# A two-layer decoder step: its linears as one float32 matmul per tile instead of three float32r products

## The edit

Every linear is now one float32 matmul per weight chunk and half, straight from the weight tile as it was loaded and from one float32 activation tile. The splitting of weights and activations goes away on ScalarE, VectorE and GpSimd, and the order of the remaining norm operations stays. The ring has eight weight tiles instead of four, and a tile is freed by the matmuls that used it instead of by its splitting. The 8 late gate tiles of a layer stay in SBUF (`room`); the 16 early ones still go to DRAM and back. The feed-forward's hidden tile is written once, and the tail of the norm's sum of squares is issued at chunk 7 of the second unit instead of chunk 5.

```diff
-RING = 4
+RING = 8
...
         def load_units(e, lo, hi):
             for v in range(lo, min(hi, V_ALL)):
                 if v >= RING:
-                    e.wait_ge(w_ready, v - RING + 1)
+                    e.wait_ge(unit_done, v - RING + 1)
...
-        def split_hi(e, v):
...
-            dst, src = w_hi[:, v % 2, :], w_raw[:, v % RING, :]
-            (e.copy(dst, src) if e is nc.scalar else e.tensor_copy(dst, src)).then_inc(whi_ready, 1)
-
-        def split_lo(e, v):
...
-            e.tensor_tensor(w_lo[:, v % 2, :], w_raw[:, v % RING, :], w_hi[:, v % 2, :].bitcast(F32), ALU.subtract).then_inc(w_ready, 1)
+        def weights(e, v):
+            e.wait_ge(raw_full[v % RING], landed(v))
...
         def unit_pe(e, v, operand, k0=0, kn=KC, first=True, last=True, widths=(HALF, HALF), chunk=None):
-            e.wait_ge(w_ready, v + 1)
+            weights(e, v)
...
-                for n, (w, x) in enumerate(((w_lo, hi), (w_hi, lo), (w_hi, hi))):
-                    at = 0
-                    for h, wd in enumerate(widths):
-                        mm = e.matmul(pg[:, ts, h, 0:wd], w[:, v % 2, wk], x[:, k0 + k, at:at + wd],
-                                      start=first and k == 0 and n == 0, stop=last and k == kn - 1 and n == 2)
-                        at += wd
+                at = 0
+                for h, wd in enumerate(widths):
+                    mm = e.matmul(pg[:, ts, h, 0:wd], w_raw[:, v % RING, wk], operand[:, k0 + k, at:at + wd],
+                                  start=first and k == 0, stop=last and k == kn - 1)
+                    at += wd
...
-            def act_high(self, e, c):
-                e.activation(act_hi[:, c, :], xT[:, c, :], ACT.Copy, scale=self.gain(c)).then_inc(hi_ready, 1)
-            def dve_low(self, e, c):
-                e.wait_ge(hi_ready, KC * self.i + c + 1)
-                e.scalar_tensor_tensor(act_lo[:, c, :], xT[:, c, :], self.gain(c), act_hi[:, c, :].bitcast(F32), ALU.mult, ALU.subtract).then_inc(lo_ready, 1)
+            def act_gain(self, e, c):
+                e.activation(act[:, c, :], xT[:, c, :], ACT.Copy, scale=self.gain(c)).then_inc(act_ready, 1)
...
-        def post_dve(e, N, Y, pre=None):
-            order = "s0 a0 s1 s2 l0 a2 s3 l1 s4 a4 l2 s5 l3 s6 a6 l4 s7 l5 l6 l7"
+        def post_dve(e, N, Y):
+            for what in "s0 a0 s1 s2 a2 s3 s4 a4 s5 s6 a6 s7".split():
...
                 def late_slot(u):
-                    return w_raw[:, (vl + u) % RING, 0:TOK]
+                    return room[:, u, :]
-                def spill_late(e, u):
-                    e.wait_ge(late_read, 2 * u + 2)
-                    e.dma_start(gate_dram.ap()[EARLY + u], late_slot(u)).then_inc(late_out[u % 2], 16)
...
```

More of the change, by code:

```diff
@@ L156, in build @@
         xT = sb(stack, "xT", [P, KC, TOK])
-        act_hi = sb(stack, "act_hi", [P, KC, TOK], F32R)
-        act_lo_at = (nc.sbuf_base + 31) // 32 * 32
-        act_lo = sb(stack, "act_lo", [P, KC, TOK], F32R)
+        act = sb(stack, "act", [P, KC, TOK])
+        room_at = (nc.sbuf_base + 31) // 32 * 32
+        room = sb(stack, "room", [P, KC, TOK])
         w_raw = sb(stack, "w_raw", [P, RING, KC * P])
-        w_hi_at = (nc.sbuf_base + 31) // 32 * 32
-        w_hi = sb(stack, "w_hi", [P, 2, KC * P], F32R)
-        w_lo = sb(stack, "w_lo", [P, 2, KC * P], F32R)
         ident = sb(stack, "ident", [P, P])
@@ L189, in build @@
         sq_ready, sq_used, ms_ready, rstd_ready = (sem(n) for n in ("sq_ready", "sq_used", "ms_ready", "rstd_ready"))
-        bc_ready, t_ready, hi_ready, op_hi, op_lo = (sem(n) for n in ("bc_ready", "t_ready", "hi_ready", "op_hi", "op_lo"))
+        bc_ready, t_ready, act_ready = (sem(n) for n in ("bc_ready", "t_ready", "act_ready"))
         ended = [sem("even_ended"), sem("odd_ended")]
-        lo_ready = sem("lo_ready")
         C = {k: nc.inline_tensor(v, "c_" + k) for k, v in shape_constants().items()}
@@ L417, in post_then_pre_act @@
                 post.ended_chunk(e, c)
-                pre.act_high(e, c)
+                pre.act_gain(e, c)
                 pre.act_square(e, c, xT[:, c, :])
-        def post_dve(e, N, Y, pre=None):
-            order = "s0 a0 s1 s2 l0 a2 s3 l1 s4 a4 l2 s5 l3 s6 a6 l4 s7 l5 l6 l7"
-            for what in order.split():
+        def post_dve(e, N, Y):
+            for what in "s0 a0 s1 s2 a2 s3 s4 a4 s5 s6 a6 s7".split():
                 c = int(what[1])
@@ L427, in post_dve @@
                     N.dve_scaled(e, c, Y[:, c, :])
-                elif what[0] == "a":
+                else:
                     N.end_post(e, c)
-                elif pre is not None:
-                    pre.dve_low(e, c)
         def post_pool(e, N, pre=None):
@@ L504, in _ @@
                 if L == 0:
-                    split_hi(e, 0)
-                    split_hi(e, 1)
                     for c in range(KC):
-                        N.act_high(e, c)
+                        N.act_gain(e, c)
                         N.act_square(e, c, xT[:, c, :])
[L510 to L513, removed]
                 e.wait_ge(ng_sc, 1)
@@ L518, in _ @@
             def _(e):
[L519 to L523, removed]
                 N.dve_mean(e)
@@ L544, in _ @@
                 for u in range(U_MG):
-                    unit_pe(e, v0 + u, (act_hi, act_lo), chunk=N.low_chunk if u == 0 else late_tail(N) if u == 1 else None)
+                    unit_pe(e, v0 + u, act, chunk=N.act_chunk if u == 0 else late_tail(N) if u == 1 else None)
                     if u == 1:
                         N.pe_spread(e)
-                e.wait_ge(ng_r, 1)
+                e.wait_ge(ng_l, 16)
                 for k in range(KC):
[L550 to L554, removed]
+                    for h in range(2):
+                        mm = e.matmul(pa[h][:, 0:HALF], ng_raw[:, k * P:(k + 1) * P], act[:, k, h * HALF:(h + 1) * HALF],
+                                      start=k == 0, stop=k == KC - 1)
                 mm.then_inc(ng_mm, 1)
@@ L566, in build @@
         cmem = at("cmem", [P, NB, 2, 2 * XH * XD], F32, offset=layer_base)
-        mix_sems = [tuple(sem(f"{n}{i}") for n in ("w1l", "w2l", "w2z", "ng_l", "ng_h", "ng_r", "ng_mm", "ng_th", "ng_sc")) for i in range(DEPTH)]
+        mix_sems = [tuple(sem(f"{n}{i}") for n in ("w1l", "w2l", "w2z", "ng_l", "ng_mm", "ng_th", "ng_sc")) for i in range(DEPTH)]
         def layer_buffers(L):
@@ L1095, in gate @@
                             for k in range(4 * late, 4 * late + 4):
[L1096 to L1099, removed]
+                                mm = e.matmul(pg[:, 1, h, 0:HALF], w_raw[:, v % RING, k * P:(k + 1) * P], act[:, k, h * HALF:(h + 1) * HALF],
+                                              start=k == 0, stop=k == KC - 1)
                             if part == 1:
@@ L1475, in late_gate @@
                             for k in range(4 * late, 4 * late + 4):
-                                wk = slice(k * P, (k + 1) * P)
-                                for m, (w, x) in enumerate(((w_lo, act_hi), (w_hi, act_lo), (w_hi, act_hi))):
-                                    mm = e.matmul(pg[:, 1, h, 0:HALF], w[:, v % 2, wk], x[:, k, h * HALF:(h + 1) * HALF],
-                                                  start=k == 0 and m == 0, stop=k == KC - 1 and m == 2)
+                                mm = e.matmul(pg[:, 1, h, 0:HALF], w_raw[:, v % RING, k * P:(k + 1) * P], act[:, k, h * HALF:(h + 1) * HALF],
+                                              start=k == 0, stop=k == KC - 1)
                             if part == 1:
@@ L1627, in _ @@
                     def _(e):
-                        for u in range(LATE - 1):
-                            split_hi(e, vl + u + 2)
                         e.wait_ge(msc, 1)
@@ L1844, in _ @@
                                 late_take((m + 3) // 2, (m + 3) % 2)
-                            if m % 2 == 0 and m // 2 + 3 <= LATE:
-                                split_lo(e, vl + m // 2 + 3)
                             q = m // 4 - 1
@@ L1890, in build @@
                 v0 = L * U_END
-                c0 = L * CONV_END
-                merged, mem_in, mem_scaled, g_done, g_tanh = (sem(n) for n in ("merged", "mem_in", "mem_scaled", "g_done", "g_tanh"))
+                merged, mem_in, mem_scaled, g_done, g_tanh, wo_ready = (sem(n) for n in ("merged", "mem_in", "mem_scaled", "g_done", "g_tanh", "wo_ready"))
                 g_in = [sem(f"g_in{m}") for m in range(KC)]
@@ L1903, in merge @@
                     e.wait_ge(unit_done, v + 1)
-                    g = [G[:, m + KC * i, :] for i in range(3)]
+                    g = [G[:, m, :], G[:, KC + m, :], room[:, m, :]]
                     e.scalar_tensor_tensor(halves(g[0]), halves(g[0]), 1.0, out_tile(v), ALU.add, ALU.mult).then_inc(evacuated(v), 1)
@@ L1919, in out_pe @@
                     for k in range(KC):
-                        wk = slice(k * P, (k + 1) * P)
-                        if m == 0:
```

(96 more changed lines are left out.)

115 lines of the change are left out of this document (22 added, 93 removed).

## The program it belongs to

```python
def mixer_block(h, lp, rel_bias, past):
    z = h @ lp['w_in']                       # 1024 -> 5644
    q, kv, ng, a, c, mg = jnp.split(z, SPLITS, axis=-1)
    ...                                      # sparse attention, two convolutions
    gm = jax.nn.sigmoid(mg.reshape(B, T, 3, D_MODEL))
    merged = (gm[:, :, 0] * (o_nsa @ lp['w_nsa_out'])
              + gm[:, :, 1] * ((a_b * y_a) @ lp['w_a_out'])
              + gm[:, :, 2] * (y_c @ lp['w_c_out']))
    return merged @ lp['w_o'], ...

def decoder_layer(x, mem_kv, past, lp, rel_bias):
    mix, st = mixer_block(rms_norm(x, g[0]), lp, rel_bias, past)
    x = x + rms_norm(mix, g[1])
    x = x + rms_norm(cross_attention(rms_norm(x, g[2]), mem_kv, lp['w_xq'], lp['w_xo']), g[3])
    x = x + rms_norm(swiglu(rms_norm(x, g[4]), lp['w_ffn_in'], lp['w_ffn_out']), g[5])   # 1024 -> 2 x 2816 -> 1024
```

## Baseline

| | before |
|---|---|
| time, median of 3 runs | 3365.21 us |
| span of the profiled execution | 3360.0 us |
| TensorE busy, matmuls (PE) | 2919.6 us, 87% |
| TensorE weight loads (PEld) | 2660.8 us, 79% |
| VectorE (DVE) | 1625.1 us, 48% |
| ScalarE (ACT) | 947.1 us, 28% |
| GpSimd (POOL) | 182.0 us, 5% |
| instructions PE / DVE / ACT | 20048 / 3350 / 2039 |
| moved by DMA | 321.50 MB, 96 GB/s |

### Its profile

One profiled execution on the slowest core, in us unless ns is written; L12 is line 12 of the kernel. 1 busy time (PEld: TensorE's weight loads), 2 busy tenths in 40 slices (PEclk: granted clock), 3 DMA queues, 4 the chain that ended last, 5 costly groups with the idle time before them and its releaser, 6 DMA issues. The chain is left out here.

```text
span 3360.0 us, 51672 instructions
## 1 busy us (share of the span) xinstructions
PE 2919.6 (87%) x20048; PEld 2660.8 (79%) x20048; DVE 1625.1 (48%) x3350; ACT 947.1 (28%) x2039; POOL 182.0 (5%) x132
## 2 busy tenths in 40 slices
PE   5989997988797698999989899799887967799997
PEld 3977776877597697999988777678766967799997
DVE  4344556767464315554243455477674442445523
ACT  2123334630033123222222233365002321322221
POOL 1000000000002002000020000000000120200001
PEclk8978998997698767999989799899877976699998
DMA  5331115534252302333332211355243340123331
GB/s 158 103 114 54 57 45 172 181 112 103 54 176 69 126 23 62 92 95 89 95 83 80 101 54 62 97 182 180 74 101 109 110 144 13 51 73 91 93 93 55
DMA packets 491015, 321.50 MB, mean 96 GB/s; under 512 B 112214, under 2 KB 464796, under 8 KB 490244
## 3 DMA queue, kind: packets, MB, share of 16 engines
q1 hardware_dynamic: 456212, 310.32, 30.5%
q10 hardware_dynamic: 34560, 7.88, 1.1%
HBM read 294.63 MB, written 32.33 MB: 97 GB/s over the span
## 5 line engine op out<-in xcount | busy, mean ns | idle before, releaser
L281 DVE TENSOR_TENSOR w_lo<-w_raw,w_hi 128x1024 fp32r<-128x1024 f32 x296 | 368.6, 1246 | 502.4 <-ACT w_hi L274 502.3
L309 PE MATMUL pg<-act_hi,w_lo 128*128 128x260 f32 x2304 | 483.3, 292 | 72.1 <-DVE act_lo L400 46.5
L309 PE MATMUL pg<-act_hi,w_hi 128*128 128x260 f32 x2304 | 477.1, 290 | 0.0
L309 PE MATMUL pg<-act_lo,w_hi 128*128 128x260 f32 x2304 | 477.1, 290 | 0.0
L309 PEld LDWEIGHTS pg<-act_hi,w_lo 128*128 128x128 f32 x2304 | 367.5, 195 | 81.1 <-DVE w_lo L281 36.7
L274 ACT CAST w_hi<-w_raw 128x1024 fp32r<-128x1024 f32 x282 | 294.2, 1044 | 425.0 <-PE pg L309 349.3
L309 PEld LDWEIGHTS pg<-act_hi,w_hi 128*128 128x128 f32 x2304 | 369.0, 196 | 0.0
L309 PEld LDWEIGHTS pg<-act_lo,w_hi 128*128 128x128 f32 x2304 | 368.3, 196 | 0.0
L1344 DVE COPY pair<-pg 64x256 f32<-64x256 f32 x512 | 218.5, 427 | 112.2 <-PE pg L1444 62.9
L1444 PE MATMUL pg<-pair,w 128*128 128x256 f32 x1024 | 264.0, 380 | 0.0
L1344 ACT COPY pair<-pg 64x256 f32<-64x256 f32 x512 | 186.3, 364 | 172.2 <-PE pg L1426 97.1
(11 more groups left out here) (446 smaller groups left out, 5174.7 us busy)
## 6 DMA issues: line engine op xcount, KB each, us to landing
ring<-in_cache_kv SPq DMA_DIRECT2D x512, 128.0 KB, 2.3
w_raw<-in_w_ffn_in SPq DMA_DIRECT2D x88, 512.0 KB, 3.7
w_raw<-in_w_in SPq DMA_DIRECT2D x80, 512.0 KB, 3.7
cmem<-in_cache_mem SPq DMA_DIRECT2D x16, 1024.0 KB, 13.3
w_raw<-in_w_ffn_out SPq DMA_DIRECT2D x32, 512.0 KB, 4.0
G<-gate_scratch SPq DMA_DIRECT2D x48, 260.0 KB, 4.1
gate_scratch<-z SPq DMA_DIRECT2D x32, 260.0 KB, 2.0
win<-in_cache_win SPq DMA_DIRECT2D x16, 512.0 KB, 5.2
```

Source lines behind the costliest of these rows:

```text
L281: e.tensor_tensor(w_lo[:, v % 2, :], w_raw[:, v % RING, :], w_hi[:, v % 2, :].bitcast(F32), ALU.subtract).then_inc(w_ready, 1)
L309: mm = e.matmul(pg[:, ts, h, 0:wd], w[:, v % 2, wk], x[:, k0 + k, at:at + wd], start=first and k == 0 and n == 0, stop=last and k == kn - ...
```

## Forecast, written ahead of the run

The prediction took TensorE as the bound where the change acts most, the feed-forward linears. It summed 3365 + 340 (dearer float32 matmuls) - 145 (waits, spill, conversions, clock) = 3560 us, 8 times in 10 between 3470 and 3650; slower with chance 0.92.

## Timing with the edit

The edit cost 3.1% of the run time.

| | before | after |
|---|---|---|
| time, median | 3363.59 us (4 runs) | 3466.48 us (4 runs) |
| ratio | | 1.0311, 95% interval 1.0287 to 1.0335 |
| mean granted clock of the profiled execution | 0.875 | 0.912 |

A forecast was written before the change was run, and what follows sets the result against it.

The forecast's parts named there:

- The price of the matmul: All linears on TensorE: 2,160 chunks grow by about 0.155 us each, plus 128 of memory width; about +340 us.
- mostly on the path: Whole kernel: most of the +340 us of added TensorE work was to lengthen the run time.
- the feed-forward is bound by TensorE: Feed-forward linears: TensorE busy for all 84.00 us of a stretch, so a chunk grows from 0.72 to 0.87 us.
- what comes back: Whole kernel: splitting leaves VectorE and ScalarE, which returns about 145 us together.
- The named waits: TensorE's waits at memory linears (43.7 us), behind norms (72.1), in attention (41.0): 40, 35 and perhaps 30 us back.
- The term of 40 us: Spill of late gates, operand conversions ahead of output linears, and a better clock where waits vanish: perhaps another 40 us back.
- perhaps 30: Attention: of TensorE's 41.0 us of waits for VectorE, partly filled by longer gate matmuls, perhaps 30 us come back.
- The memory linears: Memory linears: of 43.7 us waited for w_lo, 40 come back; their 128 chunks cost 0.43 us against 0.36.
- norms and conversions: First matmuls behind norms: 35 of 72.1 us back; conversions ahead of output linears share 40 us with gate spill and clock.
- The strongest way to the other side: Most of TensorE's 440 us idle vanishes: 400 us back, about 3305 us; faster by over 0.2% had chance 0.06.

## Review

### Why the prediction was wrong in size and right in direction

The main cause of the outcome: on TensorE one float32 matmul costs more than the three float32r products that it replaces, and the linears are most of the kernel. In the trace it is two instructions of 0.219 us for 260 columns, against three of 0.12 us; a weight chunk takes 0.875 us instead of 0.72. When three float32r products of one fixed tile were put into the new kernel in place of each float32 matmul, with nothing split, it took 3140.32 us against 3466.48 us: the float32 matmul costs 326 us there. With the splitting kept and the matmuls alone replaced, the old kernel went from 3360.89 to 3632.47 us, 272 us. Dropping the splitting, with the smaller parts of the change that go along, gives part of it back: 166 us if the linears are float32 matmuls (3632.47 to 3466.48), 221 us if they are three products (3360.89 to 3140.32). By either way round, +272 less 166 or -221 and +326, one comes from the kernel before to the kernel after: 106 us from the 3360.89 us that the kernel before took beside these runs, 103 us from the 3363.59 us beside the first runs of the kernel after.

The Trainium skill, page "FP8 and Floating Point Precision", section "TensorE Precision Notes", says that true float32 takes four passes through the array. The traces fit that: there are two instructions, and each takes 0.219 us, 1.8 times the 0.12 us of a float32r product of the same 260 columns; that an instruction makes two passes, no run here shows.

Point by point:

- The price of the matmul was predicted as about +340 us, from float32 matmuls of the cache phase at full clock. As work of TensorE at full clock it held: 326 us between the two kernels without splitting, and 0.875 us a chunk, where 0.87 had been read off. That it would be "mostly on the path" held less well where the splitting was kept: there it cost 272 us, since TensorE's busy time grew by 316 us and its idle time shrank from 440 to 398 us.
- That the feed-forward is bound by TensorE, so that the price is paid in full, held too: its two linears in two layers took 148 us longer, against 1,056 chunks x 0.155 = 164 us. With the splitting kept they took 161 us longer; the other 13 us came back with the splitting gone, about 11 of them as idle time of TensorE.
- The step that failed is what comes back, predicted as 145 us: 105 us of waits that were named (memory linears, norms, attention), and 40 us for the spill of the gates, the conversions and a better clock together. Against a price of 340 us the measured loss of 103 us leaves 237 us, and this gap is nearly all of the 94 us between the predicted 3560 us and the measured 3466 us. The named waits were nearly right: 43.7 us at the memory linears, 35.0 us behind the norms and 41.0 us in the attention went, 120 us in all. The term of 40 us was mis-sized. TensorE's idle time fell by 159 us (440 to 282 us), 39 us more than these three. Its busy time grew by 257 us instead of 340, so the clock (0.912 on the mean instead of 0.875) gave back about 83 us, an estimate from these two numbers. With three products of a fixed tile and no splitting the part of the clock shows by itself: the same 20,048 matmul instructions were 2826.3 us of busy time instead of 2919.6, 93 us less.
- By stages, the largest miss is the attention. The prediction gave back "perhaps 30" of TensorE's 41 us of waits for VectorE, filled in part by longer gate matmuls, and let the clock share 40 us with other things. With three products and no splitting the attention and cache stages of both layers were 75 us shorter. In the first part of one layer's attention, the 32 steps with gate units, 39.0 us went, and half of that, 19.4 us, was busy time at a higher clock, not waiting. Longer gate matmuls do fill waits, as predicted, but less: with the splitting kept, the transposes still waited 27.6 of 41.0 us, and the stages got 14 us longer. To shorten them, the splitting had to leave the programs of VectorE and ScalarE.
- The memory linears were predicted at 40 us back against 9 us of price, 31 us net; their stage, which also holds the chain of a norm, got 51.7 us shorter. TensorE's clock there was low before, 0.78, and 0.95 after, over the whole stage of the first layer (windows before, then after; stretch, length, busy time of PE, PEld, DVE, ACT and POOL, granted clock, DMA share, GB/s):

```profile
1026.38:1087.08 60.70, 38.85 (x243) 37.79 (x242) 30.05 (x30) 21.79 (x35) 18.66 (x11) 0.78 0.21 64
1039.58:1074.40 34.82, 34.82 (x180) 31.00 (x178) 8.99 (x13) 13.24 (x26) 14.36 (x11) 0.95 0.35 105
```

- The rest, norms and conversions, came to more as well: without splitting and with three products all other stages together were 109 us shorter in the profiled executions (237.5 + 7.2 of the start, less 75.1 and 60.8; that execution is 16 us below its kernel's median), where 35 and 40 had been set down, the 40 for the clock as well.
- The strongest way to the other side needed about 400 us back from 440 us of TensorE's idle time. 282 us of idle time remained after the change: 63 us in the stages of attention and cache, 49 in the decode, 46 in the query and cross-attention, 43 in the input projection, and less in each of the others. None of it is a wait for a low part; the longest single sums are 31 us for the gain copies behind the norms and 25 us for the cache's loads.

How the splitting held up the attention can be read in one step of the kernel before. Its timeline on TensorE, VectorE and ScalarE (start, length, instruction, idle time before it and what ended that):

```profile
290.22 0.19 ACT L1199 ACTIVATION_READ_ACCUMULATOR s_cm<-s_cm,nmx 128x1 f32 x1
...
290.63 1.03 ACT L274 CAST w_hi<-w_raw 128x1024 fp32r<-128x1024 f32 x1
...
291.69 1.23 DVE L281 TENSOR_TENSOR w_lo<-w_raw,w_hi 128x1024 fp32r<-128x1024 f32 x1 [2.59 <-ACT w_hi L274]
291.75 0.28 PE L1098 MATMUL pg<-act_hi,w_hi 128*128 128x260 f32 x1
292.84 0.16 DVE L1141 TENSOR_SCALAR den<-den 128x3 f32<-128x3 f32 x1
...
293.92 0.41 DVE L1149 TENSOR_SCALAR s_lg<-s_lg,coef 128x384 f32<-128x384 f32 x1
294.39 0.88 PE L1068 MATMUL pn<-ident,s_lg 128*128 128x128 f32 x6 [2.36 <-DVE s_lg L1149]
```

In VectorE's program the subtraction for a weight tile stands ahead of the next step of the attention. VectorE stood 2.59 us until ScalarE had rounded a weight tile that no matmul needed yet, spent 1.23 us on the subtraction, and only then normalised the probabilities that TensorE had to transpose next. ScalarE had the sums of the exponentials ready at 290.41, and VectorE took them up at 292.84, 2.4 us later; TensorE waited 2.36 us. What followed, in windows of the same kernel (columns as in the windows above; the granted clock is the third figure from the end):

```profile
289.40:292.00 2.60, 2.60 (x20) 2.07 (x18) 0.31 (x1) 2.26 (x8) 0.00 (x0) 1.00 0.15 60
292.03:294.39 2.36, 0.00 (x1) 0.01 (x1) 2.22 (x8) 0.00 (x0) 0.00 (x0) 1.00 0.20 57
296.30:302.90 6.60, 6.60 (x24) 5.03 (x23) 2.45 (x12) 2.13 (x7) 0.00 (x0) 0.51 0.01 1
```

Soon after the wait the clock stood at 0.51, 1.2 in place of 2.4 GHz, for 6.6 us in which TensorE was busy throughout. So waits of 20 us in a layer's attention cost 39 us. Over the same 32 steps the clock went with the waits: 0.91 with 20.4 us of them, 0.95 with the 13.8 us that were left when the matmuls alone were replaced, 0.99 without them. The Trainium skill, page "TensorE: Matmul & The Clock Gate", Part 1, has these two levels as the states of the clock gate and puts the slow one down to idling. The rows agree (1.00 while busy, 0.51 after the idle stretch).

What stays open: how the 39 us divide between the time that VectorE and ScalarE spent on the splitting and the order in which it stood in their programs. Moving the splitting to another place in VectorE's program was not tried. Of the 166 to 221 us that came back, it is also not shown how much belongs to the late gates kept in SBUF and to the other small changes; the ring of eight showed no gain, since with the ring of four put back the kernel took 3454.51 us, 12 us less.

### What to carry to other kernels

Price a matmul by the instructions that its type turns into and by their distance in a dense stretch at full clock: here float32 was 0.437 us for 260 columns and a float32r product 0.12 us, so that three products beat one float32 matmul by 18% on TensorE. Where TensorE is the bound, work taken from VectorE and ScalarE pays only in the stages where one of their results is awaited; read those from the waits, stage by stage, and count a wait of TensorE with the half clock that can follow it. With three products of a fixed tile and no splitting, a kernel that leaves out the real operands, the time was 3140 us: 221 us below the kernel before. That is the most that was seen to hang on the splitting and on what was changed with it; the float32 matmul that spares the splitting cost more, 326 us.

### What had not been expected of the hardware

A wait of TensorE of 2.36 us was followed by 6.6 us at 0.51 of the clock, and with the waits gone the 32 steps of one layer's attention ran at 0.99 instead of 0.91: 19.4 us less busy time for the same matmul instructions. And a deeper ring of weight tiles did not help: with eight tiles instead of four the median was 12 us higher, at the edge of the noise. What the traces show is the start, where four more loads in the same queue put a small transfer 6 us later (29.24 against 23.29 us), and TensorE waited 10.0 us for it in place of 1.9; 4.8 us were left of it at the end of the profiled executions.
